# Four-layer trunk on eight cores: final rows of two tiles inside the last FFN, first FFN products inside the RG-LRU, gated unit by consecutive tokens

**Trace summary.** One profiled execution on the slowest core, in us unless ns is written; L12 is line 12 of the kernel. 1 busy time (PEld: TensorE's weight loads), 2 busy tenths in 40 slices (PEclk: granted clock), 3 DMA queues, 4 the chain that ended last, 5 costly groups with the idle time before them and its releaser, 6 DMA issues.

```text
span 3154.1 us, 48418 instructions; the slowest of 8 cores (3114.6 to 3154.1 us)
## 1 busy us (share of the span) xinstructions
PE 2900.5 (92%) x17641; PEld 1411.8 (45%) x17890; DVE 1504.2 (48%) x2821; ACT 1351.5 (43%) x2228; POOL 89.1 (3%) x143
## 2 busy tenths in 40 slices
PE   6998999999798799999986697999999998999996
PEld 3444444444333344444445443444444444444444
DVE  2644464754788546475349754322113654212215
ACT  4524433343999643434331113533344534343343
POOL 1000000000000000000000000000000000000000
PEclk8988999999778899999988898999999999999998
DMA  9205033232001503323223664031143005113002
GB/s 196 43 1 87 1 70 62 74 71 47 1 1 25 89 8 76 62 62 71 44 71 129 48 54 61 1 54 28 27 74 54 1 1 84 28 27 54 1 1 111
DMA packets 88078, 157.74 MB, mean 50 GB/s; under 512 B 28236, under 2 KB 30564, under 8 KB 85736
## 3 DMA queue, kind: packets, MB, share of 16 engines
q0 software_dynamic: 48576, 92.54, 19.1%
q1 hardware_dynamic: 39272, 62.09, 7.8%
HBM read 218.25 MB, written 28.88 MB: 78 GB/s over the span
## 4 chain that ended last, share of the span: by engine, by line
PE 76%; DVE 12%; issue 5%; ACT 4%; DMA 2%; DVEq 0%; POOL 0%; ACTq 0%; another core or an unknown queue 0%; SPq 0%; POOLq 0%
PE ps L721 74%; DMA W<-w_in_a 1%; DVE p_tab L1599 1%; DVE c_xn L2147 1%; DVE xn_l_t L1578 1%; DVE c_wre L2177 1%; DVE c_wim L2177 1%; PE ps L725 1%; ACT sq L1176 1%; DVE p_tt L1599 0%; DVE x L1586 0%; DVE xc L2064 0%; DVE p_tab L1605 0%; PE ps L866 0%; ACT xc L1390 0%
## 5 line engine op out<-in xcount | busy, mean ns | idle before, releaser
L721 PE MATMUL ps<-xn_l_t,W 128*128 128x512 bf16 (+1 forms) x5040 | 939.2, 343 | 18.5 <-DVE xn_l_t L1578 9.3
L721 PE MATMUL ps<-hb_l,W 128*128 128x512 bf16 (+1 forms) x5026 | 925.0, 341 | 24.6 <-DVE x L1586 17.6
L1586 DVE TENSOR_TENSOR x<-ps,x 128x512 f32<-128x512 f32 (+1 forms) x720 | 423.3, 597 | 1015.4 <-PE ps L721 1013.5
L1235 ACT ACTIVATE rl<-ps 128x512 f32<-128x512 f32 (+1 forms) x640 | 332.1, 519 | 967.9 <-PE ps L721 966.9
L721 PEld LDWEIGHTS ps<-xn_l_t,W 128*128 128x128 bf16 x5120 | 436.7, 98 | 507.5 <-issue 36.9
L721 PEld LDWEIGHTS ps<-hb_l,W 128*128 128x128 bf16 x5120 | 433.0, 98 | 505.8 <-issue 25.3
L1240 ACT ACTIVATE hb_l<-rl 128x512 bf16<-128x512 f32 (+1 forms) x640 | 355.1, 555 | 59.7 <-ACT rl L1235 1.1
L721 PE MATMUL ps<-xnT,W 128*128 128x512 bf16 (+1 forms) x1258 | 250.9, 361 | 15.0 <-DVE xnT L1906 4.6
L721 PEld LDWEIGHTS ps<-xnT,W 128*128 128x128 bf16 x1280 | 113.9, 103 | 149.7 <-issue 68.9
L1176 ACT ACTIVATE sq<-x 128x4096 bf16<-128x4096 f32 (+5 forms) x51 | 136.5, 2677 | 98.0 <-DVEq L1859 51.7
L1578 DVE SCALAR_TENSOR_TENSOR xn_l_t<-x,gains,rs 128x512 bf16<-128x512 f32 (+1 forms) x160 | 92.9, 653 | 161.8 <-ACT rs L1190 161.8
(11 more groups left out here) (252 smaller groups left out, 2131.6 us busy)
## 6 DMA issues: line engine op xcount, KB each, us to landing
W<-w_ff POOLq DMA_DIRECT2D x64, 1024.0 KB, 14.6
xin<-xp SPq DMA_DIRECT2D x16, 512.0 KB, 6.8
W<-w_in_a POOLq DMA_DIRECT2D x8, 1024.0 KB, 16.2
t_scr<-p_tab SPq DMA_DIRECT2D x8, 1024.0 KB, 4.2
c_tab<-t_scr SPq DMA_DIRECT2D x8, 1024.0 KB, 6.5
y_p<-yo SPq DMA_DIRECT2D x16, 512.0 KB, 4.6
c_wt<-w_scr SPq DMA_DIRECT2D x8, 768.0 KB, 5.1
W<-w_out_a POOLq DMA_DIRECT2D x4, 1024.0 KB, 14.1
```

What stands on the lines that cost most here:

```text
L721: ins = pe.matmul(out, lhsT=l_, rhs=r_, start=(i == 0), stop=(i == n - 1))
L1235: act.activation(out=rl[:, :w], in_=ps[:, bk, :w], func=AF.Relu).then_inc(a_free, 1)
L1586: dve.tensor_tensor(x[:, oc, t0:t0 + w], ps[:, bk, :w], x[:, oc, t0:t0 + w], ALU.add).then_inc(d_free, 1)
```

**Starting point.**

| | before |
|---|---|
| time, median of 3 runs (lowest, highest) | 3134.62 us (3133.62, 3565.78) |
| profiled execution: its own time | 3155.12 us |
| profiled execution: span of the slowest core, core 0 | 3154.1 us |
| spans of the eight cores | 3114.6 to 3154.1 us |
| TensorE busy in that span | 2900.5 us (92%) |
| VectorE, ScalarE busy | 1504.2 us (48%), 1351.5 us (43%) |
| chain that ended last, by engine | PE 76%, DVE 12%, issue 5%, ACT 4%, DMA 2% |

**Task.**

```python
def trunk(x, ...):                      # DEPTH = 4 layers
    for layer in range(DEPTH):
        h = rmsnorm(x, norm_mix[layer])
        # layers 0 and 3: chunk_sgu;  layer 1: rglru_block;  layer 2: s5_block
        x = x + mixer(h)
        x = x + square(relu(rmsnorm(x, norm_ffn[layer]) @ w1)) @ w2     # 1024 -> 4096 -> 1024
    return rmsnorm(x, norm_f), states...

def rglru_block(...):
    ...
    _, hs = lax.associative_scan(comb, (a, bx), axis=1)
    y = (hs * gate) @ w_out             # and hs[:, -1] is returned as the new state

def s5_block(...):
    ...
    g = gelu(y)
    o_a, o_b = split(g @ w_glu, 2)
    return o_a * sigmoid(o_b), final states (re, im)
```

**Patch.** Three stretches are rearranged. FFN 3's last quarter now holds the final norm of tiles 0, 1 and 2 and the turning and storing of the rows of tiles 0 and 1; the buffers of these results move to weight slots that are no longer read and to places of the FFN's inputs. At the end of the RG-LRU the first four of eight products of FFN 1's first step are issued ahead of the turning of the last states, and the norm that feeds them is scaled between the two halves of the tile-3 sums. In the S5 mixer the GLU takes 64 groups of 8 consecutive tokens per step, the transposes of the sample states are spread over four steps in place of two, and FFN 2's first norm is made inside the GLU.

```diff
 # ffn, TensorE
-                for fc in range(8):
+                for fc in range(4 if l == 1 and n == 0 else 0, 8):
                     bk = A.fill()
                     acc(ps[:, bk, :w], [(W1[:, kc, fc * 128:(fc + 1) * 128], f_xn[l][t][:, kc, :w])
                                         for kc in range(8)], a_full)
-                    if q == 0 and t < 4 and fc == 3:
+                    if q == 0 and t < 4 and fc == (4 if l == 1 and t == 0 else 3):
                         norm(M0[st] + t + 1, TILES[t + 1][1])
-            if l == 2:
-                norm(M0[st], 512)
...
                 out_proj(TILES[t][1], W2, f_hb[l][n % 2], 0, 4)
+                if l == 3 and 16 <= n < 19:
+                    norm(M0["out"] + n - 16, 512)
+                    if n > 16:
+                        rows_out(n - 17, 0, 2)
                 out_proj(TILES[t][1], W2, f_hb[l][n % 2], 4, 8)
+                if l == 3 and 17 <= n < 19:
+                    rows_out(n - 17, 2, 4)
 # rg, TensorE
             turned([(lambda c: r_rows[:, c, :], 128, 51)])
+            W1 = w_ready(wb0 + 3)
+            pe.wait_ge(s_xn, M0["ffn1"] + 1)
+            for fc in range(4):
+                bk = A.fill()
+                acc(ps[:, bk, :], [(W1[:, kc, fc * 128:(fc + 1) * 128], f_xn[1][0][:, kc, :]) for kc in range(8)], a_full)
             pe.wait_ge(s_ho, 1)
             turned([(lambda c: r_hs_o[:, c, :], 128, 17)])
 # s5, TensorE (GLU step T)
-                if T in (2, 3):
+                if T < 4:
                     pe.wait_ge(s_Xs, 2)
-                    for q8 in range(8):
+                    for q8 in range(4):
...
+                if T == 2:
+                    norm(M0["ffn2"], 512)
 # out, TensorE
+        def rows_out(t, first, last):
+            rows = min(TILES[t][1], 128)
+            pe.wait_ge(s_xn, M0["out"] + t + 1)
+            for bi in range(first, last):
+                for R, hh, at_ in ((A, 0, turn_a), (Dr, 1, turn_d)):
+                    bk = R.fill()
+                    for j_ in range(4):
+                        ins = turn(bk, j_ * 128, o_xf[t % 2][:, 4 * hh + j_, bi * 128:bi * 128 + rows], 128, rows)
+                    ins.then_inc(R.full, 1)
+                    at_[4 * t + bi] = R.k
         def out():
+            norm(M0["out"] + 3, 512)
+            rows_out(2, 0, 4)
+            norm(M0["out"] + 4, 64)
+            rows_out(3, 0, 4)
+            rows_out(4, 0, 1)
 # ffn, ScalarE
+                    if l == 3 and n >= 17 and fc == 4:
+                        act.wait_ge(d_free, ff2_job(l, n - 2))
+                        norm_sq(*TILES[n - 17])
...
+                if l == 3 and n >= 17:
+                    norm_rt(M0["out"] + n - 17, 512)
+                    if n > 17:
+                        rows_out(n - 18)
 # s5, ScalarE
+            act.wait_ge(s_Xs, 2)
             for T in range(5):
+                table(GELU)
...
+                if T == 1:
+                    act.wait_ge(d_free, s5_gate(7))
+                    norm_sq(*TILES[0])
+                if T == 2:
+                    norm_rt(M0["ffn2"], 512)
 # out, ScalarE
+            for t in (3, 4):
+                act.wait_ge(d_free, ff2_job(3, 15 + t))
+                norm_sq(*TILES[t])
+                norm_rt(M0["out"] + t, TILES[t][1])
+                rows_out(t - 1)
+            rows_out(4)
 # ffn, VectorE (step n)
+                if l == 3 and 17 <= n < 19:
+                    rows_out(n - 17, 0, 2)
                 resid(n % 5, 4, 8)
+                if l == 3 and 17 <= n < 19:
+                    rows_out(n - 17, 2, 4)
+                if l == 3 and 16 <= n < 19:
+                    norm_out(n - 16)
 # rg, VectorE
+            gated_input(RG)
             sums(3, 0, 4)
-            gated_input(RG)
+            first_norm("ffn1")
             sums(3, 4, 8)
-            first_norm("ffn1")
 # s5, VectorE (GLU step T)
-                if T in (2, 3):
-                    for q8 in range(8):
-                        if T == 3 and q8 == 0:
-                            dve.wait_ge(s_sod, 48)
+                if T < 4:
+                    for q8 in range(4):
+                        if T > 0 and q8 == 0:
+                            dve.wait_ge(s_sod, 32 + 16 * T)
                         bk = Dr.take(dve)
                         dve.tensor_copy(c_so[:, 512 * q8:512 * q8 + 512], ps[:16, bk, :]).then_inc(d_free, 1)
+                if T == 2:
+                    first_norm("ffn2")
 # out, VectorE
+            norm_out(3)
+            rows_out(2, 0, 4)
+            norm_out(4)
+            rows_out(3, 0, 4)
+            rows_out(4, 0, 1)
 # GLU operands
-        return c_u[:, fc, 2 * T:2 * T + 2, 0:NB] if T < 4 else c_u[:, fc, 0:4, NB:NBS]
+        return c_u[:, fc, :, 64 * T:64 * T + 64] if T < 4 else c_u[:, fc, 0:4, NB:NBS]
-            return x[:, oc, 0:NP].rearrange("p (k i) -> p i k", i=EL)[:, 2 * T:2 * T + 2, :]
+            return x[:, oc, 512 * T:512 * T + 512].rearrange("p (k i) -> p i k", i=EL)
```

More of the change, by code:

```diff
@@ L60, in ff1_job @@
     m = 5 * q + t
-    between = (m >= 1) + 2 * sum(n2 + 2 <= m for n1, n2 in STEPS) if l < 2 else 0
+    between = (m >= 1) + 2 * sum(n2 + 2 <= m for n1, n2 in STEPS) if l < 2 else {18: 1, 19: 6}.get(m, 0) if l == 3 else 0
     return A0["ffn%d" % l] + (min(9 * t + 10, 45) if q == 0 else 45 + 40 * (q - 1) + 8 * t + 8) + between
@@ L67, in ff2_job @@
     between = sum((n1 < n) + (n2 <= n) for n1, n2 in STEPS) if l < 2 else 0
-    return D0["ffn%d" % l] + 8 * (n + 1) + between
+    turned = {17: 2, 18: 6, 19: 8}.get(n, 0) if l == 3 else 0
+    return D0["ffn%d" % l] + 8 * (n + 1) + between + turned
 def chunk_at(l, n, which):
@@ L83, in s5_a @@
                          "y": [51 + 10 * (c + 1) if c < 7 else 127 for c in range(8)],
-                         "gate": range(128, 168)}[what][i]
+                         "gate": [128 + m + (m >= 24) for m in range(40)]}[what][i]
 def s5_gate(m):
-    return D0["mix2"] + 32 + m + 1 + (8 if m >= 24 else 0) + (8 if m >= 32 else 0)
+    return D0["mix2"] + 32 + m + 1 + 4 * (m // 8)
 RG = 16
@@ L250, in build @@
         slots = [4, 0, 1, 2, 3, 5] if l_ % 3 == 0 else [0, 1, 2, 3, 4, 5]
-        f_xn.append([nc.alloc_sbuf_tensor_at("xn_l%d_t%d" % (l_, i), [128, 8, 512], BF16, offset=region + 8192 * slots[i])
+        f_xn.append([nc.alloc_sbuf_tensor_at("xn_l%d_t%d" % (l_, i), [128, 8, 512], BF16, offset=region + (54272 if l_ == 2 and i == 0 else 8192 * slots[i]))
                      for i in range(4)])
@@ L396, in build @@
     c_sin = at("c_sin", [16, 4096], F32, offset=c_w0_at)
-    c_gate = [at("c_gate%d" % i, [128, 512], F32, offset=sq_at + 2048 * i) for i in range(2)]
+    c_gate = [at("c_gate%d" % i, [128, 512], F32, offset=region + 2048 * i) for i in range(2)]
     c_gate32 = [at("c_gs%d" % i, [128, 32, NSEQ], F32, offset=c_w0_at + 10240 + 2048 * i) for i in range(2)]
-    c_so = at("c_so", [16, 4096], F32, offset=c_w0_at)
+    c_so = at("c_so", [16, 2048], F32, offset=c_w0_at)
     s_wb = [sem("s_wb0"), sem("s_wb1")]
@@ L411, in s5_g @@
     def s5_g(T, fc):
-        return c_u[:, fc, 2 * T:2 * T + 2, 0:NB] if T < 4 else c_u[:, fc, 0:4, NB:NBS]
+        return c_u[:, fc, :, 64 * T:64 * T + 64] if T < 4 else c_u[:, fc, 0:4, NB:NBS]
     def s5_cols(ap, T):
-        return ap[:, 0:512].rearrange("p (i k) -> p i k", i=2) if T < 4 else ap[:, 0:64].rearrange("p (i b) -> p i b", i=4)
+        return ap[:, 0:512].rearrange("p (i k) -> p i k", i=EL) if T < 4 else ap[:, 0:64].rearrange("p (i b) -> p i b", i=4)
     def s5_x(oc, T):
         if T < 4:
-            return x[:, oc, 0:NP].rearrange("p (k i) -> p i k", i=EL)[:, 2 * T:2 * T + 2, :]
+            return x[:, oc, 512 * T:512 * T + 512].rearrange("p (k i) -> p i k", i=EL)
         return x[:, oc, NP:NT].rearrange("p (b i) -> p i b", i=4)
@@ L430, in ktw @@
         return c_wt[c % 2][:, 4096 + 128 * d:4096 + 128 * (d + 1)]
-    lay = Layout()
-    o_xf = [lay("xf%d" % i, [128, 8, 512], F32) for i in range(2)]
-    o_yo = [lay("yo%d" % i, [128, 1024], F32) for i in range(6)]
+    o_xf = [nc.alloc_sbuf_tensor_at("xf%d" % i, [128, 8, 512], F32, offset=W_at + 16384 * (2 - i)) for i in range(2)]
+    o_yo = [nc.alloc_sbuf_tensor_at("yo%d" % i, [128, 1024], F32, offset=region + o)
+            for i, o in enumerate([32768, 36864, 0, 4096, 54272, 58368])]
     s_yo = [sem("s_yo%d" % i) for i in range(6)]
@@ L681, in sp_s5 @@
                 sp.dma_start(out=O[nm].rearrange("(k q) -> q k", q=128), in_=c_Xp[:, ri]).then_inc(s_sod, 16)
[L682 to L685, removed]
+        for T in range(4):
+            half = slice(2048 * (T % 2), 2048 * (T % 2) + 2048)
+            sp.wait_ge(d_free, D0["mix2"] + 32 + 12 * (T + 1))
+            sp.dma_start(out=O["sre_s" if T < 2 else "sim_s"][:, half], in_=c_so[:]).then_inc(s_sod, 16)
+        sp.wait_ge(s_sod, 96)
         sp.sem_inc(s_stage, 1)
@@ L696, in sp_program @@
         sp_ffn("ffn3")
-        begin(sp, "out")
```

(86 more changed lines are left out.)

**Outcome.** The edit saved 0.69% of the run time.

The changed kernel takes 3111.55 us in the median of 18 runs (lowest 3106.78), the kernel before 3135.6 us in as many (lowest 3129.64). The ratio is 0.9931, with a 95% interval of 0.9904 to 0.9959: 13 to 30 us less. The ratio is that of the means of the executions (3114.9 and 3136.4 us) without those in which one group of cores got a lower TensorE clock; the medians differ by 24 us. The profiled execution took 3131.05 us, 20 us above the median, because of two cores; its slowest, core 2, is the one shown unless another is named, and cores 0 and 5 of the same execution needed 3092.1 and 3095.1 us.

A forecast was written before the change was run, and what follows sets the result against it. TensorE was taken to bound the FFNs and the GLU, but to idle behind norm chains at the three changed places. Savings of 15 us (end), 14 us (GLU) and 3 us (RG-LRU) gave 32 us, 1.0%: 3102 us, range 3086 to 3120.

The forecast's parts named there:

- GLU, forecast 14 us less: Between GLU and FFN 2: with the norm inside the GLU, 16.0 us from square to first product go, saving about 14 us.
- the moved norm product: In the GLU: the norm's sum on TensorE, moved inside the GLU, costs 1.75 us of the saving there.
- a later norm of tile 1: At FFN 2: tile 1's norm loses its head start, costing some 3 us of wait.
- a faster start of FFN 2: At FFN 2's start: the first products then run at full clock, worth about 2 us.
- End, forecast 15 us less: FFN 3 and out stage: of 51.8 us, 26 us stay and 10.5 us are added to FFN 3, saving about 15 us.
- 10.5 us of work: In FFN 3, where TensorE is full: two norm products (3.5 us) and 64 transposes (about 7 us) add 10.5 us.
- 26 us to stay in the out stage: Out stage: tile 3's norm, its neighbour's scaling, row copies on VectorE and the last store remain, put at 26 us.
- the row of 4.5 us taken for the last store: Out stage: the last store, claimed to stay behind FFN 3 with 4.5 us.
- RG-LRU, forecast 3 us less: After the RG-LRU: 32 products (7 us) fill the hole before the last states, against waits; counted as 3 us saved.
- 32 products moved into the hole: After the RG-LRU: thirty-two products, 7 us, move into the hole before the last states.
- two brakes: After the RG-LRU: VectorE's scaling between two-bank sums, and ScalarE's square before the first relu, so ring A fills; 3 us gain remains.
- strongest way to slower: Three norms in FFN 3 each stop TensorE about 11 us and the GLU's early norm stalls its ring: about 3150 us.

**Why the prediction was nearly right, and where its sum was too large.**

The main cause of the gain is that two chains of square, sum, root and scaling, during which TensorE had nothing to do, now run while TensorE works. Behind the GLU a hole of 17.4 us became one of 0.5 us, while the GLU itself grew by 3.7 us; the out stage fell from 51.8 to 24.9 us, while the work moved ahead of it made FFN 3's last quarter 15.6 us longer. Each of the two changes was also run alone: the GLU's shortened its own stretch by 12.4 us, that of the end by 11.7 us, and neither moved the other's stretch. Together this is the 24 us by which the medians differ (3135.6 and 3111.55 us). The forecast was 32 us less, 3102 us with a range of 3086 to 3120: the direction and the range hold, the sum is too large by 8 us in the medians, and 32 us lie just outside the measured interval of 13 to 30 us.

- *GLU, forecast 14 us less.* Of the 16 us from the square to FFN 2's first product, 1.75 us were to be paid for the moved norm product and 3 us for a later norm of tile 1, and a faster start of FFN 2 was to give 2 us; these terms add up to 13.3 us, not 14. Measured 13.2 us with the whole change and 12.4 us alone. The parts were the right ones: the norm product costs 1.89 us inside, FFN 2's second step waits 1.97 us instead of 0.40, 32 first products take 7.07 us instead of 8.63 (before, 8.36 to 9.95 us over the cores). What the sum left out are the transposes of the states: four bursts of 16 wait 1.56 us each where two bursts of 32 did, and take 3.6 us each where the two took 6.0, 2.4 us more in all. That the total fits so well is in part luck: the hole was 17.4 us and not 16, and the wait for tile 1 grew by 1.6 us and not by 3, which made up for the transposes.
- *End, forecast 15 us less.* 10.5 us of work was to move into FFN 3 and 26 us to stay in the out stage. The out stage was read well (24.9 us), though the row of 4.5 us taken for the last store is a store for whose buffer the last row copy waited before the change; the last store is issued behind it. FFN 3's last quarter was not read well: it grew by 15.6 us. The step that failed is that only TensorE's own work was charged to FFN 3: 10.5 us, where 15.6 us were measured. VectorE's eight scalings of tile 2 (5.38 us) were put ahead of the sums of the last, 64-token tile; TensorE filled the four banks that those sums free and stood for 5.04 us, and the norm product of tile 3 stood behind these products. With the scaling alone put behind those sums the last quarter fell from 119.9 to 113.9 us and the end by 5.1 us, to 139.5 us; the kernel took 3104.04 us, on another chip, where the kernel before took 3132.84 us (ratio 0.9911, 0.9896 to 0.9926). The Trainium skill says, in "PSUM — Partial Sum Buffer", section "Engine vs sequencer instructions", that VectorE's queue is strictly first in, first out; by that rule a sum behind eight scalings waits for all eight, and the trace agrees: the first of those sums starts at 3102.78 us, as the scalings that began at 3097.48 us end.
- *RG-LRU, forecast 3 us less.* Nothing was gained: 52.2 us after, 51.8 us before, and 51.5 us with this part alone put back in the changed kernel. The forecast was 7 us for the 32 products moved into the hole, less about 4 us for two brakes, VectorE's scaling between the sums and ScalarE's square ahead of the first relu. The two brakes were the right ones, but mis-sized: with two banks there the scaling makes TensorE wait 3.39 us, and the four groups of eight products moved ahead fill ring A, so the next one needs the first relu, which stands behind the square of tile 1: 4.72 us. A third wait was put at nothing, 1.78 us for tile 1's norm at FFN 1's second step. The three are 9.89 us, as much as the hole of 9.59 us that they replace. With that square issued before FFN 1's start the second wait fell to 1.27 us, but the stretch only by 2.6 us, since FFN 1's second step also needs tile 1's root and scaling, and on five of eight cores the scaling then began 0.7 to 2.1 us after the root, behind a parameter copy on VectorE that waited for a load. Before the change the second step started without a wait, so the products at FFN 1's start covered that norm, and moving them out of it uncovered it.

The prediction's strongest way to slower, by which each of three norms in FFN 3 stops TensorE for about 11 us and the early norm in the GLU costs what it saves, did not come true: of the three norms only the scaling of the last made TensorE stand at a full ring, for 5.04 us, and the GLU kept 12.4 us of gain when run alone.

**What to carry to other kernels.**

When a chain of norm work is moved into a stretch where TensorE is full, charge that stretch with the other engines' work too: ask in which place of VectorE's and ScalarE's order it stands, and whether TensorE's free banks last for its duration; here eight scalings ahead of one small tile's sums cost 5 us, and one place later 0.6 us, in the out stage. Filling a hole with work pulled from behind it pays if what that work used to cover is ready as well; here FFN 1's first products covered the next tile's norm, and without them the hole only moved. A step order in which a whole tile of tokens is finished early, as the GLU by consecutive tokens, is what lets the next norm start inside a stage.

**What the runs showed of the hardware.**

A wait can cost more than its length, but not every time. In one execution of the changed kernel TensorE waited 3.39 us between the sums on all eight cores. Behind that wait 16 products took 5.23 us on core 2, at a mean granted clock of 0.68, and 3.61 us on core 0, at 1.00; five cores took 4.95 to 5.29 us and three took 3.61 us:

```profile
1024.12 3.61 PE L722 MATMUL ps<-y,W 128*128 128x512 bf16 x16 [3.39 <-DVE x L2033]
```

The Trainium skill says, in "TensorE: Matmul & The Clock Gate", section "What's actually happening", that the clock has two levels, 1.2 and 2.4 GHz; the rows fit this, as in the trace of the kernel after eight products of 512 columns take 1.89 us in one place, at a granted clock of 1.00, and 3.57 us in another, at 0.50, behind the wait of 4.72 us. For a forecast of a few microseconds this spread of up to 1.7 us behind a single wait is as large as some of the terms.
